# A decoder trunk on eight cores: first loads ahead of the branch, weight slabs asked for as x tiles land

**Profiler page.** How to read it: one execution, slowest core, us unless ns; L and a number is a source line. 1 busy time by engine, 2 the same in 40 slices (tenths; PEclk the granted TensorE clock), 3 DMA queues, 4 the chain that set the end, 5 groups by cost and what they waited for, 6 DMA issues and landing times.

```text
span 2150.3 us, 29585 instructions; the slowest of 8 cores (2115.7 to 2150.3 us)
## 1 busy us (share of the span) xinstructions
PE 2050.5 (95%) x11274; PEld 1074.9 (50%) x11274; DVE 642.1 (30%) x1169; ACT 476.5 (22%) x1001; POOL 81.8 (4%) x156
## 2 busy tenths in 40 slices
PE   2999999999999999999999999999999999999996
PEld 1656575656665644444444444444444444444455
DVE  2743444543322414211123510220112111211147
ACT  2423232343553433111111200000000000000045
POOL 0000000000000000000000000000000000000000
PEclk9999999999999999999999999999999999999998
DMA  7533323132223224444463433454335343443244
GB/s 193 204 58 68 64 35 70 21 65 45 40 43 62 40 43 91 94 103 102 94 147 59 79 79 59 82 102 74 67 66 87 73 79 62 85 89 72 53 93 157
DMA packets 34433, 171.85 MB, mean 80 GB/s; under 512 B 3296, under 2 KB 10224, under 8 KB 20336
## 3 DMA queue, kind: packets, MB, share of 16 engines
q0 software_dynamic: 21488, 132.21, 34.2%
q1 hardware_dynamic: 12800, 37.67, 5.0%
HBM read 292.11 MB, written 9.96 MB: 140 GB/s over the span
## 4 chain that ended last, share of the span: by engine, by line
PE 88%; DVE 5%; issue 3%; ACT 2%; DMA 2%; SPq 0%; DVEq 0%; ACTq 0%
PE ps L626 53%; PE ps L846 18%; PE ps L651 8%; PE ps L833 5%; DMA arena<-xo 2%; DVE arena L1174 1%; PE ps L701 1%; DVE arena L1201 1%; DVE arena L1210 0%; DVE arena L1164 0%; PE ps L752 0%; PE ps L639 0%; DVE arena L1202 0%; PE ps L719 0%; DVE arena L1367 0%
## 5 line engine op out<-in xcount | busy, mean ns | idle before, releaser
L626 PE MATMUL ps<-arena 128*128 128x512 bf16 x5568 | 1237.5, 379 | 0.0
L626 PEld LDWEIGHTS ps<-arena 128*128 128x128 bf16 x5568 | 538.6, 98 | 614.4 <-issue 2.6
L846 PE MATMUL ps<-arena 128*128 128x512 bf16 (+3 forms) x2096 | 417.8, 362 | 6.6 <-DVE arena L1447 4.7
L846 PEld LDWEIGHTS ps<-arena 128*128 128x128 bf16 x2096 | 203.4, 98 | 221.8 <-issue 12.4
L651 PE MATMUL ps<-arena 128*128 128x256 bf16 x2048 | 250.0, 274 | 0.0
L1138 ACT ACTIVATE arena<-ps 128x512 f32<-128x512 f32 x88 | 52.6, 597 | 772.2 <-PE ps L626 772.1
L1447 DVE TENSOR_TENSOR arena<-arena,ps 128x512 bf16<-128x512 f32 x88 | 60.4, 687 | 533.2 <-PE ps L626 533.2
L651 PEld LDWEIGHTS ps<-arena 128*128 128x128 bf16 x2048 | 198.0, 99 | 24.9 <-issue 0.2
L1409 DVE TENSOR_TENSOR arena<-arena,ps 128x512 f32<-128x512 f32 (+3 forms) x176 | 112.3, 638 | 255.4 <-PE ps L846 255.3
L833 PE MATMUL ps<-arena 128*128 128x512 bf16 x512 | 114.6, 379 | 0.0
L1401 DVE TENSOR_TENSOR arena<-ps,arena 128x512 f32<-128x512 f32 x64 | 44.2, 691 | 208.9 <-PE ps L833 203.8
(11 more groups left out here) (96 smaller groups left out, 923.4 us busy)
## 6 DMA issues: line engine op xcount, KB each, us to landing
arena<-w_rec POOLq DMA_DIRECT2D x28, 1024.0 KB, 9.2
arena<-w_fd POOLq DMA_DIRECT2D x32, 704.0 KB, 6.9
arena<-w_fg POOLq DMA_DIRECT2D x20, 1024.0 KB, 7.6
arena<-w_fu POOLq DMA_DIRECT2D x20, 1024.0 KB, 9.4
arena<-w_ma POOLq DMA_DIRECT2D x16, 1024.0 KB, 8.1
arena<-xo SPq DMA_DIRECT2D x8, 1024.0 KB, 14.8
arena<-xp SPq DMA_DIRECT2D x8, 1024.0 KB, 5.9
arena<-w_mu POOLq DMA_DIRECT2D x16, 512.0 KB, 8.3
```

Of the source, the lines that this page charges most:

```text
L626: ins = pe.matmul(o, lhsT=wv[:, kt, c0:c0 + m], rhs=h[:, kt, :], start=kt == 0, stop=kt == KT - 1)
L846: ins = pe.matmul(o, lhsT=wv[:, kt, (nt % 2) * 128:(nt % 2) * 128 + 128], rhs=MT[:, kt, t0:t1], start=kt == 0, stop=kt == nk - 1)
```

**Starting point.**

| | us |
|---|---|
| median of three timed executions | 2446.79 |
| lowest, highest of the three | 2154.26, 2557.59 |
| span of the profiled execution, slowest core (5) | 2150.3 |
| spans of the even cores | 2115.7 to 2120.5 |
| spans of the odd cores | 2147.9 to 2150.3 |
| TensorE busy, of the span | 2050.5 (95%) |
| VectorE, ScalarE, GpSimd busy | 642.1, 476.5, 81.8 |

**Reference program.**

```python
h = rmsnorm(x, norm_mix)
proj = h @ w_in
qa, ka, va, gdown, ga, qb, kb, vb, gb, mg = jnp.split(proj, offs, axis=-1)
glog = jax.nn.log_sigmoid((gdown @ w_gla_gate_up + b_gla_gate)) / GLA_GATE_NORM
qr = rotary(heads(qb, RET_HEADS), pos)
kr = rotary(heads(kb, RET_HEADS), pos) * (RET_DK ** -0.5)
x = x + mixer_out @ w_out
x = x + swiglu(rmsnorm(x, norm_ffn), w_ffn_gate, w_ffn_up, w_ffn_down)
y = rmsnorm(x, norm_final)
```

**Patch.** The constants without the masks, the first two x tiles (with fixed addresses, the same for both programs) and the first slab are asked for before the branch. The ring's slots go round in plain order, as the gate-down weights move to a buffer outside the ring, with a semaphore of their own. The clears are made first, by 4-byte elements. The second, third and fourth slabs are asked for when the second, fifth and eighth x tile have landed. ScalarE runs one small Square right after the constants, before its first x tile.

```diff
--- before.py
+++ after.py
@@ -120,7 +120,7 @@
 
     def add(self, key, pieces):
 
-        s = (len(self.order) + (2 if len(self.order) < 4 else 0)) % 4
+        s = (len(self.order) + 2) % 4
         self.order.append(key)
         self.count[s] += 16 * pieces
         self.slot[key], self.due[key], self.before[key] = s, self.count[s], self.holder[s]
@@ -313,7 +313,7 @@
         for s in slabs:
             st.last[s] = gt.no[key]
 
-    slab(("V", 0), 1); slab(("K", 0), 1); slab(("Q", 0), 1); slab(("GD",), 1)
+    slab(("V", 0), 1); slab(("K", 0), 1); slab(("Q", 0), 1)
     for k in range(1, 8):
         slab(("G", k - 1), 1)
         slab(("V", k), 1)
@@ -331,7 +331,7 @@
             for g in range(4):
                 group(("N", it[1], g), eight)
         elif it[0] == "GD":
-            group(it, eight, ("GD",))
+            group(it, eight)
         elif it[0] == "E":
             group(it, three)
         elif it[0] in ("V", "G"):
@@ -415,7 +415,7 @@
 
 
     ring_in = [sem("ring_in%d" % i) for i in range(4)]
-    const_in = sem("const_in"); mask_in = sem("mask_in"); wgu_in = sem("wgu_in")
+    const_in = sem("const_in"); mask_in = sem("mask_in"); wgu_in = sem("wgu_in"); gd_in = sem("gd_in")
     x_in = [sem("x_in%d" % i) for i in range(3)]
     x1_in = [sem("x1_in%d" % i) for i in range(4)]
     last_in = [sem("last_in%d" % i) for i in range(4)]
@@ -446,6 +446,11 @@
     sq_ready = sem("sq_ready"); acc_ready = sem("acc_ready"); col_rstd = sem("col_rstd"); h2_ready = sem("h2_ready"); xw_ready = sem("xw_ready")
     act_own = sem("act_own"); dve_own = sem("dve_own")
 
+    AT_X = 127696
+    RING_AT = [Hv(i * 8192, 4096) for i in range(4)]
+    CST_AT = Fv(32768, NCST)
+    X_AT = [Fv(AT_X + i * 8192, D) for i in range(2)]
+
     def program(R):
 
         T_OWN, T_ALL = R.own, R.every
@@ -469,6 +474,7 @@
         O_WGU = room(1024)
         O_HTO = room(32 * T_OWN)
         O_HTP = room(32 * T_OWN)
+        room(AT_X - 16 * T_OWN - place[0])
         O_OT = room(32 * T_OWN)
         O_TAIL = place[0]
         O_QK = [room(8 * T_OWN), room(8 * T_OWN)]
@@ -496,8 +502,8 @@
         W = 352 if NB == 3 else 512
         assert O_X1 + 64 * T_OWN <= NA * 4 and O_MG + 32 * W <= NA * 4 and O_MG >= O_X1 + 48 * T_OWN
 
-        RING = [Hv(O_RING + i * 8192, 4096) for i in range(4)]
-        CST = Fv(O_CST, NCST)
+        assert (O_RING, O_CST, O_OT + 16 * T_OWN) == (0, 32768, AT_X)
+        RING, CST = RING_AT, CST_AT
         IDF = CST[:, C_ID:C_ID + 128]
         CMASK = CST[:, C_CM:C_CM + 128]
         IDB = Hv(O_IDB, 128)
@@ -511,13 +517,14 @@
         BN = [SML[:, 128 + 8 * i: 136 + 8 * i] for i in range(4)]
         ONES = Fv(O_ONES, 128)
         GDT = Hv(O_GDT, T_ALL)
+        GDW = Hv(O_KTK[0], 256)
         HT = Hv(O_HTO, 16 * T_OWN).rearrange("p (k t) -> p k t", k=16)
         if PRE:
             HTP = Hv(O_HTP, 16 * T_PRE).rearrange("p (k t) -> p k t", k=16)
         OT = Hv(O_OT, 16 * T_OWN).rearrange("p (k t) -> p k t", k=16)
         CSO = Fv(O_OT, 2 * T_OWN).rearrange("p (a t) -> p a t", a=2)
         CSP = Fv(O_OT + 8 * T_OWN, 2 * T_PRE).rearrange("p (a t) -> p a t", a=2)
-        XT = [Fv(O_OT + 16 * T_OWN, D), Fv(O_OT + 16 * T_OWN + 8192, D), Fv(O_SIL, D)]
+        XT = X_AT + [Fv(O_SIL, D)]
         XN = [Hv(O_QK[1], D), Hv(O_QK[1] + 4096, D)]
         QKV = [Hv(o, 4 * T_OWN).rearrange("p (x t) -> p x t", x=4) for o in O_QK]
         QT = [[q[:, 0, :], q[:, 2, :]] for q in QKV]
@@ -802,7 +809,8 @@
                     transposes(it[1])
                 elif kind == "GD":
                     normed(*TB[it[1]])
-                    features(it, slab(("GD",), 256).rearrange("p (k n) -> p k n", k=KT), 0, 16, hx(*TB[it[1]]))
+                    w.wait_ge(gd_in, 16)
+                    features(it, GDW.rearrange("p (k n) -> p k n", k=KT), 0, 16, hx(*TB[it[1]]))
                 elif kind in ("V", "K", "Q", "G", "M"):
                     group(it)
                 elif kind == "part":
@@ -994,6 +1002,7 @@
                         scale_state(k, j)
 
             w.wait_ge(consts_ready, 1)
+            act.activation(out=SML[:, 182:183], in_=EPSC, func=AF.Square)
             for it in ITEMS:
                 kind = it[0]
                 if kind == "X":
@@ -1482,27 +1491,29 @@
         def gpsimd(pool):
             w = Waits(pool)
 
-            for key in st.order:
+            pool.memset(Fv(O_GDT, T_ALL // 2), 0.0)
+            if NS:
+                for o in O_VS:
+                    pool.memset(Fv(o + 4096, 128), 0.0)
+                pool.memset(Fv(O_ATS, 64), 0.0)
+                pool.memset(Fv(O_QM, NS * 128), 0.0)
+            pool.memset(Fv(O_WGU, 256), 0.0).then_inc(pads_ready, 1)
+            assert (st.order[0], st.slot[st.order[0]]) == (("V", 0), 2)
+            for key in st.order[1:]:
                 s = st.slot[key]
                 if st.before[key] is not None:
                     w.wait_ge(gemm_done, st.last[st.before[key]] + 1)
                 name = key[0]
-                if key == ("GD",):
-                    pool.memset(GDT, 0.0)
-                    if NS:
-                        for buf in VS:
-                            pool.memset(buf[:, 8, :], 0.0)
-                        pool.memset(ATS, 0.0)
-                        pool.memset(QM, 0.0)
-                    pool.memset(WGU, 0.0).then_inc(pads_ready, 1)
+                if key == ("K", 0):
+                    w.wait_ge(x_in[1], 16)
+                    pool.dma_start(out=GDW, in_=w_gd).then_inc(gd_in, 16)
+                elif key == ("Q", 0):
+                    w.wait_ge(x_in[1], 32)
                     w.wait_ge(pads_ready, 1)
-                    w.wait_ge(xn_ready, 6)
                     pool.dma_start(out=WGU[0:16, :], in_=w_gup).then_inc(wgu_in, 16)
-                if key == ("Q", 0):
-                    w.wait_ge(x_in[0], 32)
-                if name == "GD":
-                    pool.dma_start(out=RING[s][:, 0:256], in_=w_gd).then_inc(ring_in[s], 16)
-                elif name == "MA":
+                elif key == ("G", 0):
+                    w.wait_ge(x_in[1], 48)
+                if name == "MA":
                     pool.dma_start(out=RING[s], in_=w_ma[key[1]]).then_inc(ring_in[s], 16)
                 elif name == "MU":
                     pool.dma_start(out=RING[s][:, 0:2048], in_=w_mu[key[1]]).then_inc(ring_in[s], 16)
@@ -1535,11 +1546,8 @@
             def load_states(g):
                 sp.dma_start(out=S0[buf_of[g]], in_=sample_states(g, sg, sr)).then_inc(s0_in[buf_of[g]], 16)
 
-            sp.dma_start(out=CST[:, 0:C_CM], in_=cst[:, 0:C_CM]).then_inc(const_in, 16)
-            for i, (t0, t1) in enumerate(TX):
+            for i, (t0, t1) in enumerate(TX[2:], 2):
                 w.wait_ge(xn_ready, i - 2)
-                if i == 3:
-                    w.wait_ge(ring_in[st.slot[("K", 0)]], 16)
                 src = xp[t0:t1, :] if t0 < T_PRE else xo[t0 - T_PRE:t1 - T_PRE, :]
                 sp.dma_start(out=XT[i % 3][0:t1 - t0, :], in_=src).then_inc(x_in[i % 3], 16)
                 if i == 3:
@@ -1615,6 +1623,7 @@
 
     @block.gpsimd
     def _(pool):
+        pool.dma_start(out=RING_AT[2], in_=w_rec[REC.index(("V", 0))]).then_inc(ring_in[2], 16)
         with pool.If((pool.partition_id() & 1) == 0):
             first[3](pool)
         with pool.Else():
@@ -1622,6 +1631,9 @@
 
     @block.sync
     def _(sp):
+        sp.dma_start(out=CST_AT[:, 0:C_CM], in_=cst[:, 0:C_CM]).then_inc(const_in, 16)
+        for i in range(2):
+            sp.dma_start(out=X_AT[i], in_=xo[i * 128:i * 128 + 128, :]).then_inc(x_in[i], 16)
         with sp.If((sp.partition_id() & 1) == 0):
             first[4](sp)
         with sp.Else():
```

**Estimate beforehand.** It took the slowest, odd cores to be TensorE-bound (95% busy) except at the start, where x tiles are awaited. Terms 8 + 3 + 1 = 12 us gave 2142 us against 2154.26 us, range 2134 to 2151 us.

**Effect.** Run time went down by 0.56%.

| | before | changed |
|---|---|---|
| undisturbed executions, us | 2153.58, 2154.26 | 2141.71, 2141.76, 2142.42, 2143.38 |
| median, us | 2153.9 | 2142.09 |
| ratio, 95% interval | | 0.9944 (0.9920 to 0.9968) |
| spans of the odd cores, us | 2147.9 to 2150.3 | 2137.5 to 2141.8 |
| spans of the even cores, us | 2115.7 to 2120.5 | 2101.1 to 2105.0 |

The change makes the kernel 0.56% faster, about 12 us by the times and 8.5 us by the profiled spans (2150.3 against 2141.8). In every execution whose core spans are on record the time is 1.5 to 1.7 us over the longest span, so the profiled execution of the kernel before would be one of about 2152 us (an estimate from its span): one of its faster ones.

What follows compares the result with a forecast made beforehand.

Steps and rivals of the forecast that it cites:

- What bounds the start: Odd cores' start: DMA engines are full, so what counts is when first bytes are asked for and what stands ahead.
- 8 us for the loads ahead of the branch: Before the branch: asking early for constants, two x tiles and first slab takes back 8.4 us of issue, counted as 8.
- 3 us for asking for the query slab later: Fifth x tile's load: the query slab shared the engines with it; asking at that tile's landing gives about 3 us.
- 1 us for the table load: ScalarE's start: its 1.28 us table load stood before the first tile, not the later ones; counted as 1 us.
- A later tile can neither be hurried nor lost: From about 60 us on: VectorE is busy 17.3 of 20 us, so the lead is carried on.
- Later slabs and the freed slot are worth nothing: After 127 us: the early gate slab and freed slot find TensorE already without gaps, worth nothing.
- The strongest other way, 2160 us: At the branch: early bulk loads hold up instruction fetches, key and query slabs land late; some 6 us lost.

**Why the prediction's total came out although two of its parts were wrong.**

The main cause of the measured outcome: the odd cores, which set the end, are held in the first 55 us by loads into a row of three x buffers, and the change keeps the 16 DMA engines busy there. Two things do it. First, the constants, two x tiles and the first slab are asked for at 1.1 to 2.4 us, ahead of the branch, and not at 5.8 to 12 us behind it: in the first 20 us the DMA engines of core 5 worked 17.4 us and not 7.7. With these loads put back behind the branch the last (sixteenth) x tile was transposed 6.9 us later (124.5 against 117.6 us, mean of the odd cores) and the kernel took about 2150 us instead of 2142. Second, SyncE no longer waits for the key slab before it asks for the fourth x tile. This was measured on a kernel with the rest of the change but with the key and query slabs asked for at their old places: with the wait put back the engines' share at 25 to 30 us on core 5 fell from 0.97 to 0.32, the last x tile came at 121.0 and not at 117.1 us, and the kernel took 2146.3 and not 2144.0 us (timed on two chips, with intervals that overlap; the traces carry this one). Behind the last x tile nothing changed (2020 to 2025 us to the end of the span, before and after).

The prediction point by point:

- **What bounds the start: right, but not for the whole of it.** It said that the DMA engines are full and that what counts is when the first bytes are asked for. The lead at the last x tile, 8.9 us, was carried to the end of the spans, 8.7 us. But on cores 3 and 7 the DMA engines of the kernel before fell to a share of 0.38 and 0.47 at 34 to 35 us and of 0.02 at 35 to 36 us, as SyncE waited for the key slab until 35.5 us before it asked for the next x tile; only core 5 had been read.
- **8 us for the loads ahead of the branch: right size only in company.** The first tile was transposed 5.7 to 13.3 us earlier on the odd cores (28.5 to 17.0 us on core 5), and the loads gave 6.9 us at the last tile, and some 8 us of time, with the rest of the change in place. With them alone the last tile came only 3.5 us earlier (122.9 against 126.5). The prediction did not ask what would stop the lead from being carried.
- **3 us for asking for the query slab later: this step failed.** It held that the query slab shared the engines with the fifth tile and that moving it away frees them. But the key slab moved in: it went from 10.8 to 20.2 us on core 5. From ask to landing the fifth tile took 17.6 us there, before 15.4. With both slabs asked for at their old places the fifth tile was transposed 1.9 us earlier than in the changed kernel, the sixth 0.9 us and the last 0.5 us earlier, where the step would have all three some 3 us later. The term is worth nothing that the traces show; the times (2144.0 and 2142.1 us) are too close to decide it alone.
- **The wait taken out: left out of the sum.** SyncE's wait for the key slab stood in the diff as a removed line. The trace of core 5, which alone was read, showed it 4.7 us long and off the chain: the fifth tile was asked for at 35.23 us, when the second was normed, whatever the wait. On cores 3 and 7 it was 11.3 and 11.6 us and set that request: on core 3 the key slab landed at 35.5 us and the fifth tile was asked for at 36.74 us, where the second tile had been transposed at 32.1. Taking the wait out of the kernel before brought the last x tile 2.4 us earlier and the time 1.8 us down, the latter at the edge of the noise; with the early loads in place it is worth 3.9 us at the last x tile. This term took the place of the 3 us.
- **1 us for the table load: no sign of it.** With the early loads but without the early table load the first tile was transposed at 17.0 to 18.0 us; in the changed kernel at 17.0 to 18.6. In neither kernel did ScalarE wait for the first tile itself. In the changed kernel it started the load when VectorE had prepared the constants, at 11.4 to 13.0 us, so its 1.28 us still stood right before the first tile's square.
- **A later tile can neither be hurried nor lost: right, on a row that does not show it for the whole stretch.** From the fifth to the last tile it took 72.6 us before and 72.4 after. The 17.3 of 20 us of VectorE are those of 100 to 120 us; from 60 to 100 us TensorE was the fuller engine on core 5 (19.5 of each 20 us, VectorE 16.2 and 16.1).
- **Later slabs and the freed slot are worth nothing: right on the odd cores.** From the last x tile to the end it took 2021 to 2024 us before and 2020 to 2025 us after.
- **The strongest other way, 2160 us: its mechanism was there, its price not.** It held that loads ahead of the branch delay the engines' way through it. SyncE issued its first load behind the branch at 15.3 to 16.8 us in the changed kernel, and at 9.7 to 10.3 us with only one tile ahead of the branch. Yet that kernel was no faster (2145.0 us, its last x tile 2.4 us later), for its DMA engines were less busy meanwhile (share 0.42 at 5 to 10 us on core 5, against 0.97).

The total of 12 us, and 2142 us, agree with the measured 2142.09 us, but one term of 3 us was worth nothing and one of 2 to 4 us was missing; they happened to cancel. That is luck, and the profiled spans show 8.5 us of the 12. The forecast was made against 2154.26 us, the lowest of the three times then known; against their median of 2446.79 us it would have been 12%, which is no gain of this change.

The Trainium skill, "DMA: Bandwidth & Descriptors", section "Queues, rings and completion order", says that each DMA engine takes turns between the queues that have work for it; the later issue behind bulk loads (15.3 to 16.8 us against 9.7 to 10.3) agrees with that, if the instruction queues that the profile lists share those engines, which no run here isolates.

**What to carry to other kernels.**

In a start that is bound by loads, count the time in which the DMA engines stand still before the awaited tile, not the time at which one tile is asked for; a request that is put off did not help here, where another of the same size took its place ahead of the tile. When loads are moved forward, look for every wait of the issuing engine on something that lands later: a wait that hid behind the old order can become the one that leaves the DMA engines idle. With only the loads moved, SyncE's wait for the key slab went from 4.7 to 10.1 us on core 5 and from none to 10.9 us on core 1. Read all cores that can be the slowest, since in the kernel before the same wait was 0, 11.3, 4.7 and 11.6 us long on cores 1, 3, 5 and 7, which run the same program.

**What the runs showed of the hardware.**

- The branch was not free, and not equal for both sides. Before the change SyncE's first load behind it was issued at 2.6 to 2.9 us on the even cores and at 5.8 to 6.7 us on the odd ones, which take the other side; its next one came at 3.1 to 3.3 and at 10.0 to 11.1 us. The Trainium skill, "Runtime: NRT & Kernel Launch", section "Instruction fetch mechanics", says that a branch to a target outside the loaded window makes the engine wait for a fetch of it. The times agree in their order (in the kernel the odd cores' program stands behind the even cores'), but no run isolates the fetch.
- GpSimd's clears took time by elements, not bytes: on core 0, 8192 elements of 2 bytes took 6.94 us before, and the same bytes as 4096 of 4 bytes 3.50 us after (128x8192 bf16 and 128x4096 f32). The Trainium skill, "VectorE: DVE Perf Modes", section "Zero memsets can be issued as uint32 (trn2)", says for VectorE that a memset takes a cycle per element whatever the type; on GpSimd, too, the time halves with the elements here. This clear stands in the even cores' program alone, so it is off the path of the cores that end last.
- The even cores gained more, 2119.4 to 2101.1 us on core 0 (spans), and mostly not by the early loads: these alone left the even cores at 2117.4 to 2118.3 us, and the changed kernel with the loads behind the branch had 2097.3 to 2100.9 us. SyncE's wait makes some 4 us of it: with the key and query slabs asked for at their old places the even cores' spans had a mean of 2105.6 us, and of 2109.7 us with the wait put back. Which of the other parts does the rest was not tested, as these cores do not set the time.
